# First norm from a turned copy of x: slab 0 unit by unit over all row tiles, the root applied after the products

**Profiler page.** How to read it: one execution, slowest core, us unless ns; L and a number is a source line. 1 busy time by engine, 2 the same in 40 slices (tenths; PEclk the granted TensorE clock), 3 DMA queues, 4 the chain that set the end, 5 groups by cost and what they waited for, 6 DMA issues and landing times.

```text
span 1191.0 us, 16691 instructions
## 1 busy us (share of the span) xinstructions
PE 1175.3 (99%) x6182; PEld 950.3 (80%) x6184; DVE 702.9 (59%) x1081; ACT 485.0 (41%) x874; POOL 24.7 (2%) x23
## 2 busy tenths in 40 slices
PE   8999999999999999999999999999999999999997
PEld 5877776688888888888888886578988888888886
DVE  7786567768777776753688235847633333333335
ACT  6655444535334334324541113845541532432431
POOL 0000000000000000000000003400000000000000
PEclk9999999999999999999999999999999999999999
DMA  6322211218667676644325221132333222223301
GB/s 228 124 72 71 72 36 54 72 64 284 223 213 241 207 254 208 213 145 142 123 72 174 85 71 46 54 126 71 108 105 106 98 97 89 106 88 93 119 19 71
DMA packets 76573, 144.27 MB, mean 121 GB/s; under 512 B 7347, under 2 KB 11315, under 8 KB 76500
## 3 DMA queue, kind: packets, MB, share of 16 engines
q1 hardware_dynamic: 54882, 99.12, 25.3%
q10 hardware_dynamic: 21618, 44.18, 11.6%
HBM read 140.36 MB, written 2.13 MB: 120 GB/s over the span
## 4 chain that ended last, share of the span: by engine, by line
PE 91%; DVE 5%; ACT 2%; issue 1%; DMA 0%; DVEq 0%; ACTq 0%
PE gemm L1091 25%; PE gemm L1093 25%; PE gemm L1092 25%; PE aux L1132 1%; PE aux L1338 1%; PE gemm L1378 1%; PE gemm L1379 1%; PE gemm L1380 1%; DVE nmax L2192 1%; PE aux L1091 1%; PE aux L1615 1%; PE gemm L1275 1%; PE aux L1093 1%; PE aux L1092 1%; PE gemm L1288 1%
## 5 line engine op out<-in xcount | busy, mean ns | idle before, releaser
L1091 PE MATMUL gemm<-xt_hi,w_hi 128*128 128x512 f32 (+1 forms) x704 | 254.4, 361 | 0.3 <-DVE xt_lo L1697 0.3
L1093 PE MATMUL gemm<-xt_hi,w_lo 128*128 128x512 f32 (+1 forms) x704 | 253.7, 360 | 0.0
L1092 PE MATMUL gemm<-xt_lo,w_hi 128*128 128x512 f32 (+1 forms) x704 | 253.5, 360 | 0.0
L1707 DVE TENSOR_TENSOR w_lo<-w_raw,w_hi 128x1024 fp32r<-128x1024 f32 (+1 forms) x176 | 208.0, 1210 | 31.0 <-ACT w_hi L840 26.3
L1091 PE MATMUL gemm<-w_hi,ht_hi 128*128 128x512 f32 (+1 forms) x512 | 198.9, 389 | 0.0
L1093 PE MATMUL gemm<-w_hi,ht_lo 128*128 128x512 f32 (+1 forms) x512 | 198.5, 388 | 0.0
L1092 PE MATMUL gemm<-w_lo,ht_hi 128*128 128x512 f32 (+1 forms) x512 | 198.3, 387 | 0.0
L840 ACT ACTIVATE w_hi<-w_raw 128x1024 fp32r<-128x1024 f32 x124 | 124.0, 1049 | 172.5 <-PE gemm L1093 127.9
L1091 PEld LDWEIGHTS gemm<-xt_hi,w_hi 128*128 128x128 f32 x704 | 132.7, 189 | 21.6 <-DVE xt_lo L1697 0.5
L1092 PEld LDWEIGHTS gemm<-xt_lo,w_hi 128*128 128x128 f32 x704 | 132.7, 188 | 20.1
L1093 PEld LDWEIGHTS gemm<-xt_hi,w_lo 128*128 128x128 f32 x704 | 132.7, 189 | 20.1
(11 more groups left out here) (271 smaller groups left out, 1412.1 us busy)
## 6 DMA issues: line engine op xcount, KB each, us to landing
wm<-in_w_mod ACTq DMA_DIRECT2D x64, 512.0 KB, 4.7
w_raw<-in_w_in SPq DMA_DIRECT2D x32, 512.0 KB, 4.4
w_raw<-in_w_up SPq DMA_DIRECT2D x32, 512.0 KB, 3.8
w_raw<-in_w_down SPq DMA_DIRECT2D x32, 512.0 KB, 5.6
w_raw<-in_w_mlp_in SPq DMA_DIRECT2D x32, 512.0 KB, 3.8
w_raw<-in_w_mlp_out SPq DMA_DIRECT2D x32, 512.0 KB, 4.4
w_raw<-in_w_out SPq DMA_DIRECT2D x16, 512.0 KB, 3.9
x<-in_x SPq DMA_DIRECT2D x4, 512.0 KB, 6.5
```

The source lines that it names most:

```text
L1091: pe.matmul(bank, lh, rh, start=(k == 0), stop=False)
L1092: pe.matmul(bank, lh, rl, start=False, stop=False)
L1093: mm = pe.matmul(bank, ll, rh, start=False, stop=(k == KT - 1))
L1707: dve.tensor_tensor(w_lo[slot(s)][:, ks, 0:width], raw[q][:, :, 0:width], w_hi[slot(s)][:, ks, 0:width].bitcast(F32), ALU.subtract).then_i ...
```

**Old kernel.**

| what | value |
|---|---|
| median of 3 runs | 1192.47 us (1192.09 to 1193.83) |
| the profiled execution: span from first to last instruction | 1191.0 us |
| PE busy | 1175.3 us (99%), 6182 instructions |
| DVE busy, ACT busy | 702.9 us (59%), 485.0 us (41%) |
| chain of work that ended last | PE 91%, DVE 5%, ACT 2%, issue 1% |

**Task.**

```python
xn = rmsnorm(x, attn_norm_g)                 # x * rsqrt(mean(x*x) + EPS) * g, per token
proj = jnp.einsum('bsd,de->bse', xn, w_in)
qa, ka, va, qb, kb, vb, f_logit = jnp.split(proj, IN_SPLITS, axis=-1)
qa = rmsnorm(qa.reshape(b, s, A_HEADS, HEAD_DIM), q_norm_a)   # 8 heads of 64
ka = rmsnorm(ka.reshape(b, s, A_KV_HEADS, HEAD_DIM), k_norm_a)   # 2 heads
out_a = swa_sinks_attention(qa, ka, va, sink_logits)
```

**Modification.**

- A copy of x that is turned on the host (`x_turned`, features on partitions) is loaded by ACT's queue in the pieces k-tile 0, k-tile 1, then three units; the gain comes as eight columns (`gain1`, 128 x 8). SP loads slab 0 (unit 0 in two halves) and, behind it, the four row tiles of x, then the identity and the small vectors.
- ACT makes `xt_hi` straight from `x_turned` with the gain as a per-partition scale (`x_high`); DVE makes `xt_lo` in one operation (`x_low`). No row is turned for the first norm, the two gain matmuls and the `xr` tiles of this norm are gone.
- The root of every row tile is now multiplied in behind the products (`root1`), as it was for row tile 0: as a scale of the squares, of v_a and flog, of `qn` and of v_b. The squares of x are taken after slab 0 is split.
- `FIRST` now runs slab 0 for all four row tiles, then slab 1. `first_products` takes slab 0 unit by unit, each pass over all four row tiles; in the last unit the row tiles finish one by one. Slab 1's four products follow, with the head turns 0, 1, 2, and 3 and 4 in their middle.
- ACT's loop stores u = g - 4 in round g, and the fifth store (`head_gain(4)`) stands behind the loop. The splits of slab 2 stand in rounds 5 and 6. The first scores' wait, by the same expression, is for five stores now.

The diff, order and loads, ACT:

```diff
-FIRST = ((0, 0), (0, 1), (0, 2), (1, 0), (1, 1), (1, 2), (1, 3), (0, 3))
+FIRST = ((0, 0), (0, 1), (0, 2), (0, 3), (1, 0), (1, 1), (1, 2), (1, 3))
...
-            x_tile(0)
...
-                    if s == 0 and q == 0:
-                        small(ident[:], t["c_ident"], ident_loaded)
-                    if s == 0 and q:
-                        x_tile(q)
-
-            for s, (c0, width) in enumerate(IN1_COLS):
+
+            def first_unit():
+
+                c0, width = IN1_COLS[0]
+                for k in range(UK):
+                    sp.dma_start(raw[0][:, k, 0:width], t["w_in"][k * P:(k + 1) * P, c0:c0 + width]
+                                 ).then_inc(first_loaded if k == 0 else raw_loaded[0], 16)
+
+            first_unit()
+            for q in range(1, UQ):
+                unit(q, rows(t["w_in"], 0, q)[:, :, IN1_COLS[0][0]:IN1_COLS[0][0] + IN1_COLS[0][1]], IN1_COLS[0][1], None)
+            for m in range(TT):
+                x_tile(m)
+            small(ident[:], t["c_ident"], ident_loaded)
...
-            load(gain_row[:], t["attn_norm_g"].rearrange("(a n) -> a n", a=1), gain1_loaded)
+            for k in range(UK):
+                load(x_turned[:, k, :], t["x_turned"][:, k, :], first_turned if k == 0 else turned_loaded[0])
+                if k == 0:
+                    load(gain1[:], t["attn_norm_g"], gain1_loaded)
+            for q in range(1, UQ):
+                load(x_turned[:, UK * q:UK * (q + 1), :], t["x_turned"][:, UK * q:UK * (q + 1), :], turned_loaded[q])
...
-            first_squares(0)
-            high_of(0, 0)
-            first_root(STAT_N1)
-            xt_high(NT_1, 0, halves=[0])
-            high_of(0, 1)
-            xt_high(NT_1, 0, halves=[1])
-            first_squares(1)
-            high_of(0, 2)
-            act.wait_ge(gain_spread, 2)
-            did(act.activation(gain1[:, NC:D], gp[3][:], ACT.Copy), gain_copied_act)
-            first_root(STAT_N1 + 1)
-            high_of(0, 3)
+            def x_high(k):
+
+                act.wait_ge(*x_arrived(k))
+                did(act.activation(xt_hi[:, k, :], x_turned[:, k, :], ACT.Copy, scale=gain1[:, k:k + 1]), xt_hi_done)
+
+            act.wait_ge(gain1_loaded, 16)
+            x_high(0)
+            act.wait_ge(first_loaded, 16)
+            act.activation(w_hi[0][:, 0, :], raw[0][:, 0, :], ACT.Copy).then_inc(first_split, 1)
+            x_high(1)
+            act.wait_ge(raw_loaded[0], 16)
+            act.activation(w_hi[0][:, 1, :], raw[0][:, 1, :], ACT.Copy).then_inc(hi_split, 1)
+            for q in range(1, UQ):
+                x_high(UK * q)
+                x_high(UK * q + 1)
+                high_of(0, q)
+            for m in range(TT):
+                first_squares(m)
+                if m:
+                    first_root(STAT_N1 + m - 1)
+            high_of(1, 0)
+            first_root(STAT_N1 + TT - 1)
+            high_of(1, 1)
...
-                if g == 0:
-                    act.wait_ge(rs_done, 4)
+                if g < TT:
+                    act.wait_ge(rs_done, 2 * (m + 1))
                 did(act.activation(qsq[:, 0:heads * HD], banks[in_bank(g)][:, 0:heads * HD], ACT.Square,
-                                   **late_root(m)), hsq_done)
+                                   scale=root1(m)), hsq_done)
...
-            first_squares(2)
-            xt_high(NT_1 + 1, 1)
-            first_root(STAT_N1 + 2)
-            high_of(1, 0)
-            high_of(1, 1)
-            first_squares(3)
-            head_squares(0)
-            xt_high(NT_1 + 2, 2)
-            first_root(STAT_N1 + 3)
-            head_roots(0)
-            high_of(1, 2)
-            high_of(1, 3)
-            xt_high(NT_1 + 3, 3)
-            head_squares(1)
-            head_roots(1)
-
-            act.wait_ge(xr_ready, 4)
             load(alibi[:], t["c_alibi"], alibi_loaded)
-
             act.wait_ge(heads_loaded, 16 * 8)
 
-            for g, (s, m) in list(enumerate(FIRST))[2:]:
-                if g >= 3:
-                    head_gain(g - 3)
-                if g == 7:
-                    high_of(2, 2)
-                    high_of(2, 3)
+            for g, (s, m) in enumerate(FIRST):
+                if g >= 4:
+                    head_gain(g - 4)
+                if g in (5, 6):
+                    high_of(2, 2 * (g - 5))
+                    high_of(2, 2 * (g - 5) + 1)
                 head_squares(g)
-                if g == 6:
-                    high_of(2, 0)
-                    high_of(2, 1)
+                if g == 0:
+                    high_of(1, 2)
+                    high_of(1, 3)
                 head_roots(g)
                 if s == 1:
-                    did(act.activation(v_a[:, m, :], gp[g % 4][:, P:2 * P], ACT.Copy, **late_root(m)), v_copied)
-                    did(act.activation(flog[:, m, :], gp[g % 4][:, 256:KV_W], ACT.Copy, **late_root(m)), v_copied)
+                    did(act.activation(v_a[:, m, :], gp[g % 4][:, P:2 * P], ACT.Copy, scale=root1(m)), v_copied)
+                    did(act.activation(flog[:, m, :], gp[g % 4][:, 256:KV_W], ACT.Copy, scale=root1(m)), v_copied)
+            head_gain(4)
```

PE:

```diff
-            def first_product():
...
+            def first_products():
+
...
+                def step(m, k, lhs, w):
+                    return pe.matmul(gp[m][:], lhs[:, k, m * P:(m + 1) * P], w[0][:, k, :],
+                                     start=(lhs is xt_hi and w is w_hi and k == 0), stop=(w is w_lo and k == KT - 1))
 
                 pe.wait_ge(xt_hi_done, 1)
+                pe.wait_ge(first_split, 1)
+                for m in range(TT):
+                    step(m, 0, xt_hi, w_hi)
+                pe.wait_ge(xt_lo_done, 1)
+                for m in range(TT):
+                    step(m, 0, xt_lo, w_hi)
+                pe.wait_ge(xt_hi_done, 2)
                 pe.wait_ge(hi_split, 1)
...
+                for m in range(TT):
+                    step(m, 1, xt_hi, w_hi)
+                pe.wait_ge(first_rest, 1)
+                for m in range(TT):
+                    step(m, 0, xt_hi, w_lo)
+                pe.wait_ge(xt_lo_done, 2)
...
+                for m in range(TT):
+                    step(m, 1, xt_hi, w_lo)
+                for q in range(1, UQ):
+                    ks = (UK * q, UK * q + 1)
+                    pe.wait_ge(xt_hi_done, ks[1] + 1)
+                    pe.wait_ge(hi_split, q + 1)
+                    if q < UQ - 1:
+                        for k in ks:
+                            for m in range(TT):
+                                step(m, k, xt_hi, w_hi)
+                        pe.wait_ge(xt_lo_done, ks[1] + 1)
+                        for k in ks:
+                            for m in range(TT):
+                                step(m, k, xt_lo, w_hi)
+                        pe.wait_ge(unit_split, q + 1)
+                        for k in ks:
+                            for m in range(TT):
+                                step(m, k, xt_hi, w_lo)
+                        continue
+                    pe.wait_ge(xt_lo_done, ks[1] + 1)
+                    pe.wait_ge(unit_split, q + 1)
+                    for m in range(TT):
+                        for k in ks:
+                            step(m, k, xt_hi, w_hi)
+                            step(m, k, xt_lo, w_hi)
+                            mm = step(m, k, xt_hi, w_lo)
+                        mm.then_inc(gemm_done, 1)
...
-                if g < TT - 1:
-                    turn_rows(NT_1 + g + 1)
-                if g >= 3:
-                    if g == 3:
-                        pe.wait_ge(xt_lo_done, 2 * TT)
-                    turn_heads(g - 3)
-
-            first_product()
-            for g, (s, m) in list(enumerate(FIRST))[1:]:
-                if g == 3:
-                    split_ready(1)
-                if g < 3 or g == 6:
-                    pe.wait_ge(xt_lo_done, 2 * (NT_1 + m + 1))
-                product(g, gp[g % 4], tokens(xt_hi, xt_lo, m), w_cols(s, KV_W if s == 1 else NC),
-                        KV_W if s == 1 else NC, wait_free=g >= 4, mid=lambda: between(g),
-                        mid_k=2 if g < TT - 1 else KT // 2)
+                for u in {4: (0,), 5: (1,), 6: (2,), 7: (3, 4)}[g]:
+                    if u == 0:
+                        pe.wait_ge(ident_loaded, 16)
+                    turn_heads(u)
+
+            first_products()
+            split_ready(1)
+            for g, (s, m) in list(enumerate(FIRST))[TT:]:
+                product(g, gp[g % 4], tokens(xt_hi, xt_lo, m), w_cols(s, KV_W), KV_W, mid=lambda: between(g), mid_k=5)
```

DVE:

```diff
-            def first_rows(m):
+            def x_low(k):
+
+                dve.wait_ge(*x_arrived(k))
+                dve.wait_ge(xt_hi_done, k + 1)
+                did(dve.scalar_tensor_tensor(xt_lo[:, k, :], x_turned[:, k, :], gain1[:, k:k + 1],
+                                             xt_hi[:, k, :].bitcast(F32), ALU.mult, ALU.subtract), xt_lo_done)
...
+            for q in range(1, UQ):
```

(50 more changed lines are left out.)

107 lines of the change are left out of this document (34 added, 73 removed).

**Estimate beforehand.** PE bounds the kernel, so the end follows the first scores, delayed by the chain of rounds on ACT and DVE. Span 1191.0 + 5.6 (later scores) + 1.5 (slow pace) = 1198.1, median 1199.6 us; range 1195.5 to 1203.6.

**Effect.** Slower: a run takes 0.65% more time than it did.

The changed kernel takes 1200.38 us (median of four runs, 1199.94 to 1200.99) against 1192.45 us of the kernel before: 1.0065 times as long, 95% interval 1.0052 to 1.0077. Its profiled execution has a span of 1198.9 us, 7.9 more than the span before.

A forecast was written before the change was run, and what follows sets the result against it.

The forecast's parts named there:

- What decides the end: From the first scores (51.19) PE runs a fixed list of work, so the end moves as their start moves.
- PE's start: Start of the kernel: first bytes usable at 4.65, ACT's first copy and split follow, PE starts at 6.1 us.
- The slow pace at the start: First 512-column matmuls, slab 0: 0.41 apart instead of 0.23 over 3.4 us, costing 1.5 us.
- The cover of a microsecond: At the first means: PE's side would give 27.3 against 28.5, hiding PE's start by about a microsecond.
- The rounds: Head rounds on ACT and DVE, first means to first scores: 28.3 us, so scores at 56.8, 5.6 later.
- The slow pace: Matmuls behind PE's 12 us stand before the first scores: slow clock level again, costing 1.5 us.
- the bounds: Chain start 1.8 earlier to 2.5 later, slow pace 0 to 3.0: 1196.3 to 1203.6 us.
- The sum: Whole kernel: 1191.0 + 5.6 + 1.5 = 1198.1 us span; median 1.47 above, 1199.6 us.
- No fall of the pace: Rival, behind the wait for the first scores: PE resumes at 0.23, 1198.1 us; chance 0.20.
- Late bytes: Rival, loads at the start: bytes come late, chain of rounds starts 2.5 later, 1202.1 us; chance 0.13.
- Rounds that don't bind: Rival, head rounds: they overlap more, falling under 22.7; 1186.3 us if PE's side decides; chance 0.08.
- only half: Rival, head rounds: they come to about 23, earlier start and later store cancel, 1192.5 us; chance 0.09.

The follow-up runs named there:

- the first experiment: Changed kernel plus 86 added matmuls of 264 columns between PE's last product of slab 1 and the first scores, so PE doesn't stand: 1198.05 us.

**Why the prediction came out as it did.**

- **What decides the end.** The end was to move as the start of the first scores moves. Shown: span less turn is the same within 0.7 us in twelve kernels.
- **PE's start.** Reckoned at 6.1, measured at 7.19; timelines of ACT and PE at the start, and the first matmuls after the slow ones:

```profile
5.66 0.72 ACT L656 ACTIVATE xt_hi<-x_turned,gain 128x512 fp32r<-128x512 f32 x1 [3.63 <-DMA gain<-in_attn_norm_g]
...
7.19 2.04 PE L1155 MATMUL gemm<-w_hi,xt_hi 128*128 128x512 f32 x4 [7.19 <-ACT w_hi L661]
...
12.19 1.07 PE L1155 MATMUL gemm<-w_lo,xt_hi 128*128 128x512 f32 x4
```

The bytes were reckoned usable at 4.65 by the rates, and the first piece of turned x did land at about 4.6 (3.8 behind its issue at 0.78). But the gain, 4 KB issued at 1.22, took 4.4, and ACT's first copy waited for it until 5.66: the sum had no term for the gain. The slow pace at the start was too short in the sum as well: the first twelve matmuls took 12.19 - 7.19 = 5.0 where twelve at 0.23 are 2.7, so it cost 2.3 and not 1.5. Both together put the last matmul of slab 0 at 31.00 where it was to end by 29.7; PE's products were done at 45.8 (reckoned 45).
- **The cover of a microsecond** over PE's start was not there: at the first means PE was the later side, by 0.35. So the first means ended at 29.08 instead of 28.5: 0.35 of that is PE's side, the rest is DVE, which came free at 27.84 and not 27.6.
- **The rounds.** Reckoned 3.8, 2.93, 2.93, 2.5, 5.0, 5.0, 4.3 and 1.85, in all 28.3; measured 3.70, 2.93, 2.93, 2.53, 4.84, 4.84, 4.15 and 1.88, in all 27.8. This is the step that carries the sign, and walking the handoffs row by row gave it within 2%. The scores at 56.88 for 56.8 are closer than the steps are: 0.6 too early at the first means and 0.5 too long in the rounds cancel, which is luck.
- **The slow pace** is the term that was mis-sized: 1.5 for what the first experiment measured as 2.3. I took the length of the slow stretch from the start of the kernel, 3.4 us, and wrote that a PE out of a long wait is nearest to that row. It was slow for nearly twice as long, from 56.88 to 63.13, and the bounds (0 to 3.0) held it. The granted clock, which read 1.00 at the start and was counted for the rival without a fall, reads 0.50 here. Without the term the forecast would have been 1198.1, 2.3 short of the result. The Trainium skill, "TensorE: Matmul & The Clock Gate", Part 1: The HAM clock gate, states that an idle PE falls back to its slow level. The changed kernel agrees: PE stood for 11.05 us, and the clock read 0.50 behind it.
- **The sum.** 1199.6 against 1200.38, and in span 1198.1 against 1198.9: nearly all of the 0.8 is the pace (2.26 for 1.5). The lower end of the range, 1195.5, doesn't follow from the bounds, which give 1196.3; nothing hangs on it here.
- **The rivals.** No fall of the pace: refuted by the run that kept PE busy. Late bytes: only the gain came late, and with the longer slow pace at the start that cost 0.35 at the first means, not 2.5. Rounds that don't bind, or only half: refuted as the kernel stands, where they took 27.8; but the place that this rival named is real. Once the splits, the stores and the sinks stood in waits of the same rounds, the scores started at 46.96, and the kernel was as fast as before.
